# Sixteen block turns on VectorE in place of two transposes on TensorE, for ten of eleven gated FFN pieces

## The diff under test

In each feed-forward stage, pieces 0 to 9 of both tiles are no longer transposed by TensorE. VectorE turns each right after it has made it, by 16 operations: each reads 32 partitions and two strips of 32 columns and writes the two turned blocks into one quarter of the partitions of a new 128x256 area of `Z` (`moved`), in the order quarter, half, row. ScalarE's `f_hi` and VectorE's `f_lo` read `moved` in place of PSUM, for tile 0 one step later than before; `f_hi` now also waits by itself until the down product of the piece before has been done. The eleventh piece is turned by TensorE as before.

```diff
...
@@ -277,6 +284,12 @@
         bgate = Z[:, 8192:10240]
 
 
+        MOVED = 2760
+
+        def moved(t):
+            return Z[:, MOVED + FC * t:MOVED + FC * t + FC].rearrange("p (q k s) -> p k q s", q=4, k=2)
+
+
         loaded = [sem(f"loaded{i}") for i in range(R)]
         hi_done, split_done = sem("hi_done"), sem("split_done")
         done = two("done")
@@ -299,6 +312,7 @@
         xsq, xsum, xrs = two("xsq"), two("xsum"), two("xrs")
 
         silu, fm, tf, fhi, flo = two("silu"), two("fm"), two("tf"), two("fhi"), two("flo")
+        blocked = two("blocked")
 
         lat_out, pfree, kvo = two("lat_out"), two("pfree"), two("kvo")
         lsq, lsum, lrs, lnorm = two("lsq"), two("lsum"), two("lrs"), two("lnorm")
@@ -770,23 +784,30 @@
                 l, e = divmod(F - LAYERS, 2)
                 return s_f22(l) if e else s_f21(l)
 
-            def f_hi_out(t, F, j):
-                act.wait_ge(tf[t], NJ * F + j + 1)
-                nc.scalar.activation(f_buf(j, t)[0], T(t, 256).rearrange("p (k s) -> p k s", k=2), ACT.Copy
+            def f_hi_out(t, F, j, g0):
+                if j == NJ - 1:
+                    act.wait_ge(tf[t], F + 1)
+                    nc.scalar.activation(f_buf(j, t)[0], T(t, 256).rearrange("p (k s) -> p k s", k=2), ACT.Copy
+                                         ).then_inc(fhi[t], 1)
+                    return
+                act.wait_ge(blocked[t], (NJ - 1) * F + j + 1)
+                if j:
+
+                    act.wait_ge(done[t], used(g0 + dn_unit(j - 1)))
+                nc.scalar.activation(f_buf(j, t)[0].rearrange("p k (q s) -> p k q s", q=4), moved(t), ACT.Copy
                                      ).then_inc(fhi[t], 1)
 
             def ffn_step(t, F, i, g0):
                 if i == 1:
                     gate_silu(t, F, 0, g0)
-                elif (t, i) == (0, 2):
-                    f_hi_out(0, F, 0)
                 elif i % 3 == 0 and 3 <= i <= 30:
+                    if i == 3:
+                        f_hi_out(t, F, 0, g0)
                     gate_silu(t, F, i // 3, g0)
-                elif t == 0 and i % 3 == 1 and 4 <= i <= 31:
-                    f_hi_out(0, F, i // 3)
-                    f_hi_out(1, F, i // 3 - 1)
-                elif (t, i) == (1, NFFN - 2):
-                    f_hi_out(1, F, NJ - 1)
+                elif i % 3 == 2 and 5 <= i <= 29:
+                    f_hi_out(t, F, i // 3, g0)
+                elif i == NFFN - 2:
+                    f_hi_out(t, F, NJ - 1, g0)
 
             def swiglu(F, g0):
                 for k in range(2, NFFN - 1):
@@ -1226,24 +1247,41 @@
                 V.scalar_tensor_tensor(out=ffn[:, t, :], in0=gu_bank(t, j)[:, FC:2 * FC], scalar=rsx[:, t:t + 1],
                                        in1=gate[:, t, :], op0=ALU.mult, op1=ALU.mult).then_inc(fm[t], 1)
 
+            def turn_blocks(t, F, j):
+
+                dve.wait_ge(fm[t], NJ * F + j + 1)
+                for q in range(4):
+                    for b in range(4):
+                        c0 = MOVED + FC * t + 64 * q
+                        src = ffn[32 * q:32 * q + 32, t, :].rearrange("p (k b c) -> p b k c", k=2, b=4)[:, b]
+                        ins = V.transpose(Z[32 * b:32 * b + 32, c0:c0 + 64].rearrange("p (k s) -> p k s", k=2), src)
+                ins.then_inc(blocked[t], 1)
+
             def f_low(t, F, j):
                 dve.wait_ge(fhi[t], NJ * F + j + 1)
                 hi_, lo_ = f_buf(j, t)
-                V.tensor_tensor(lo_, T(t, 256).rearrange("p (k s) -> p k s", k=2), hi_.bitcast(F32), ALU.subtract
-                                ).then_inc(flo[t], 1)
+                if j == NJ - 1:
+                    V.tensor_tensor(lo_, T(t, 256).rearrange("p (k s) -> p k s", k=2), hi_.bitcast(F32), ALU.subtract
+                                    ).then_inc(flo[t], 1)
+                else:
+                    quarters = "p k (q s) -> p k q s"
+                    V.tensor_tensor(lo_.rearrange(quarters, q=4), moved(t), hi_.bitcast(F32).rearrange(quarters, q=4),
+                                    ALU.subtract).then_inc(flo[t], 1)
 
             def ffn_step(t, F, i):
                 if i == 1:
                     mult(t, F, 0)
-                elif (t, i) == (0, 2):
-                    f_low(0, F, 0)
+                    turn_blocks(t, F, 0)
                 elif i % 3 == 0 and 3 <= i <= 30:
+                    if i == 3:
+                        f_low(t, F, 0)
                     mult(t, F, i // 3)
-                elif t == 0 and i % 3 == 1 and 4 <= i <= 31:
-                    f_low(0, F, i // 3)
-                    f_low(1, F, i // 3 - 1)
-                elif (t, i) == (1, NFFN - 2):
-                    f_low(1, F, NJ - 1)
+                    if i < 30:
+                        turn_blocks(t, F, i // 3)
+                elif i % 3 == 2 and 5 <= i <= 29:
+                    f_low(t, F, i // 3)
+                elif i == NFFN - 2:
+                    f_low(t, F, NJ - 1)
 
             def swiglu(F, g0, between=None):
                 for k in range(2, NFFN - 1):
@@ -1762,20 +1800,20 @@
             for l in range(LAYERS):
                 s, g0 = s_mix1(l), base1(l) + FFN1
                 hooks = mixing1(l)
-                boundary(s, g0 - 1, *hooks, lambda: mult(0, f_1(l), 0))
+                boundary(s, g0 - 1, *hooks, lambda: ffn_step(0, f_1(l), 1))
                 swiglu(f_1(l), g0, bands if l == 0 else None)
                 if l + 1 < LAYERS:
                     end_of_ffn(s_ffn1(l), f_1(l), g0, nothing)
                 else:
-                    end_of_ffn(s_ffn1(l), f_1(l), g0, lambda: mult(0, f_21(0), 0))
+                    end_of_ffn(s_ffn1(l), f_1(l), g0, lambda: ffn_step(0, f_21(0), 1))
             for l in range(LAYERS):
                 swiglu(f_21(l), base2(l))
                 end_of_ffn(s_f21(l), f_21(l), base2(l), nothing)
                 mixing2(l)
                 g0 = mixer2(l) + 37
-                boundary(s_mix2(l), g0 - 1, nothing, nothing, nothing, nothing, lambda: mult(0, f_22(l), 0))
+                boundary(s_mix2(l), g0 - 1, nothing, nothing, nothing, nothing, lambda: ffn_step(0, f_22(l), 1))
                 swiglu(f_22(l), g0)
-                end_of_ffn(s_f22(l), f_22(l), g0, lambda: mult(0, f_21(l + 1), 0))
+                end_of_ffn(s_f22(l), f_22(l), g0, lambda: ffn_step(0, f_21(l + 1), 1))
 
         @block.tensor
         def _(pe):
@@ -1874,16 +1912,12 @@
                         gate_up(t, 0, i, middle)
                     elif i < 4:
                         gate_up(t, 1, i - 2, middle)
-                        if (t, i) == (0, 2):
-                            turn_f(0, 0)
                     elif i == NFFN - 1:
                         last_down(t)
                     elif i % 3 == 1:
                         down(t, i // 3 - 1, middle)
-                        if t == 0:
-                            turn_f(0, i // 3)
-
-                            turn_f(1, i // 3 - 1)
+                        if (t, i) == (0, NFFN - 2):
+                            turn_f(0, NJ - 1)
                     else:
                         gate_up(t, (i + 1) // 3, (i + 1) % 3, middle)
 
```

More of the change, by code:

```diff
@@ L115, in f_22, with ffn_base @@
     return LAYERS + 2 * l + 1
+def ffn_base(F):
+    if F < LAYERS:
+        return base1(F) + FFN1
+    l, e = divmod(F - LAYERS, 2)
+    return mixer2(l) + 37 if e else base2(l)
 def gu_unit(j, h):
```

## What the kernel has to compute

```python
D_MODEL, SEQ, DEPTH = 1024, 256, 2
D_FF_2 = 2816          # D_FF of the first block is 2816 too

def swiglu(h, w_gate_up, w_down):
    gu = h @ w_gate_up
    g, u = jnp.split(gu, 2, axis=-1)
    return (jax.nn.silu(g) * u) @ w_down
...
        f = jax.nn.silu(jnp.einsum('bsd,df->bsf', h, w_gate[l])) * jnp.einsum('bsd,df->bsf', h, w_up[l])
        f = jnp.einsum('bsf,fd->bsd', f, w_down[l])
...
        x = x + 0.5 * rms_norm(swiglu(rms_norm(x, ffn1_pre[l]), ffn1_w_gate_up[l], ffn1_w_down[l]), ffn1_post[l])
```

## Baseline

| what | value |
|---|---|
| median of three runs | 1812.62 us (1811.68 to 1812.63) |
| the profiled execution | 1811.79 us, its span 1810.1 us |
| TensorE matmul (PE) busy | 1797.6 us, 99% of the span |
| VectorE (DVE) busy | 1104.2 us, 61%, 1444 instructions |
| ScalarE (ACT) busy | 912.0 us, 50% |
| low parts of weights, `wlo`, 128x1024 (DVE) | 608 of 1.214 us, 715.4 us |
| gate times up, `inner`, 128x256 (DVE) | 120 of 0.480 us, 57.6 us |
| low half of a turned piece, `f_lo` (DVE) | 126 of 0.416 us, 47.4 us |
| transposes of gated pieces (PE) | 264, 0.272 us recorded each |
| chain that ended last | PE 99% |
| granted TensorE clock | 0.9 or more of full speed in all 40 slices |

### One profiled run, no edit

How to read it: one execution, slowest core, us unless ns; L and a number is a source line. 1 busy time by engine, 2 the same in 40 slices (tenths; PEclk the granted TensorE clock), 3 DMA queues, 4 the chain that set the end, 5 groups by cost and what they waited for, 6 DMA issues and landing times.

```text
span 1810.1 us, 21875 instructions
## 1 busy us (share of the span) xinstructions
PE 1797.6 (99%) x8663; PEld 1506.0 (83%) x8663; DVE 1104.2 (61%) x1444; ACT 912.0 (50%) x1382; POOL 95.8 (5%) x209
## 2 busy tenths in 40 slices
PE   8999999999999999999999999999999999999998
PEld 7888888888888888888888888888888888888887
DVE  8867655876555665556666755565555566575554
ACT  6655444665444544445454544454444545454443
POOL 4001000201000010001000100001000100010000
PEclk9999999999999999999999999999999999999999
DMA  7335555633555565556555565557555655555552
GB/s 260 125 109 186 187 190 182 178 126 117 188 187 193 176 223 191 189 187 208 177 182 191 165 205 187 186 165 238 188 189 186 209 169 180 192 175 192 186 187 92
DMA packets 221462, 327.80 MB, mean 181 GB/s; under 512 B 10576, under 2 KB 156528, under 8 KB 221104
## 3 DMA queue, kind: packets, MB, share of 16 engines
q1 hardware_dynamic: 218880, 318.64, 54.1%
q0 software_dynamic: 2176, 7.75, 1.3%
q10 hardware_dynamic: 304, 0.01, 0.0%
HBM read 325.31 MB, written 1.05 MB: 180 GB/s over the span
## 4 chain that ended last, share of the span: by engine, by line
PE 99%; DMA 0%; DVE 0%; ACT 0%; issue 0%; DVEq 0%; POOLq 0%; SPq 0%; POOL 0%; ACTq 0%
PE Dp L1785 18%; PE Dp L1787 18%; PE Dp L1786 18%; PE Gp L1785 12%; PE Gp L1787 12%; PE Gp L1786 12%; PE Tp L1844 2%; PE Gp L1976 1%; PE Tp L1967 1%; PE Dp L2000 1%; PE Gp L1800 0%; PE Tp L1800 0%; PE Gp L1988 0%; PE Tp L2000 0%; PE Dp L1976 0%; DMA raw<-in_w_in 0%
## 5 line engine op out<-in xcount | busy, mean ns | idle before, releaser
L1124 DVE TENSOR_TENSOR wlo<-raw,whi 128x1024 fp32r<-128x1024 f32 (+1 forms) x608 | 715.4, 1214 | 467.5 <-ACT whi L668 467.2
L668 ACT ACTIVATE whi<-raw 128x1024 fp32r<-128x1024 f32 (+1 forms) x608 | 607.8, 1046 | 435.4 <-PE Dp L1787 292.4
L1785 PE MATMUL Gp<-whi,a_hi 128*128 128x512 f32 x960 | 379.6, 395 | 0.0
L1787 PE MATMUL Gp<-whi,a_lo 128*128 128x512 f32 x960 | 374.3, 390 | 0.0
L1786 PE MATMUL Gp<-wlo,a_hi 128*128 128x512 f32 x960 | 373.5, 389 | 0.0
L1785 PE MATMUL Dp<-whi,a_hi 128*128 128x512 f32 (+2 forms) x768 | 293.8, 383 | 3.2 <-DVE a_lo L1189 3.0
L1787 PE MATMUL Dp<-whi,a_lo 128*128 128x512 f32 (+2 forms) x768 | 288.1, 375 | 0.0
L1786 PE MATMUL Dp<-wlo,a_hi 128*128 128x512 f32 (+2 forms) x768 | 287.6, 374 | 0.0
L1787 PEld LDWEIGHTS Gp<-whi,a_lo 128*128 128x128 f32 x960 | 180.2, 188 | 38.5
L1786 PEld LDWEIGHTS Gp<-wlo,a_hi 128*128 128x128 f32 x960 | 180.5, 188 | 35.9
L1785 PEld LDWEIGHTS Gp<-whi,a_hi 128*128 128x128 f32 x960 | 180.3, 188 | 35.4
(11 more groups left out here) (260 smaller groups left out, 1536.4 us busy)
## 6 DMA issues: line engine op xcount, KB each, us to landing
raw<-in_ffn_w_gate_up SPq DMA_DIRECT2D x176, 512.0 KB, 4.7
raw<-in_w_in SPq DMA_DIRECT2D x132, 512.0 KB, 4.7
raw<-in_ffn_w_down SPq DMA_DIRECT2D x88, 512.0 KB, 4.4
raw<-in_w_gate SPq DMA_DIRECT2D x44, 512.0 KB, 4.0
raw<-in_w_up SPq DMA_DIRECT2D x44, 512.0 KB, 5.0
raw<-in_w_down SPq DMA_DIRECT2D x44, 512.0 KB, 4.3
raw<-in_w_out SPq DMA_DIRECT2D x16, 512.0 KB, 4.1
raw<-in_w_pool_out SPq DMA_DIRECT2D x16, 512.0 KB, 4.2
```

The costliest lines, as they stand in the source:

```text
L668: return nc.scalar.activation(whi[g % W][0:rows, c0:c0 + n], raw[g % R][0:rows, c0:c0 + n], ACT.Copy).then_inc(hi_done, 1)
L1124: return V.tensor_tensor(wlo[g % W][0:rows, c0:c0 + n], raw[g % R][0:rows, c0:c0 + n], whi[g % W][0:rows, c0:c0 + n].bitcast(F32), ALU.sub ...
L1785: mm(o, hi, wh, start=start, stop=False, skip_group_check=True)
L1787: return mm(o, lo, wh, start=False, stop=stop, skip_group_check=True)
```

## Measured

The edit cost 8.4% of the run time.

The changed kernel takes 1964.33 us (1963.75 to 1965.89, four runs) against 1812.62 us; the ratio is 1.0839, 95% interval 1.082 to 1.0858. It is 152 us slower.

What follows compares the result with a forecast made beforehand. The prediction took TensorE to bound the kernel: some 29 us of transposes removed, less 8 us lost at the starts of six stages, about 21 us net, so 1792 us, range 1784 to 1822.

Steps and rivals of the forecast that it cites:

- TensorE is the bound and is freed of some 29 us: TensorE, 99% of the chain, loses 54 groups of four transposes, six pairs and six half groups: some 29 us, all on the path.
- The groups of four: Four transposes on TensorE in a feed-forward stage, claimed to cost some 0.48 us a group; 54 such groups are taken away.
- Operations of 64 elements start 0.15 us apart, so a piece costs 2.4 us: VectorE's added turns of 32x64, sixteen a piece, were priced at 0.15 us each; two pieces fall in each period.
- VectorE comes to 14 of 16.3 us in a period: In a period of six times 2.72 us, VectorE's work was to rise from about 9 us to 14 us.
- The order leaves room for about 0.17 us a turn: Turns stand ahead of low parts of the next weights; up to about 0.17 us a turn, TensorE need not wait.
- At the starts of the stages 6 to 9 us are lost: At each of six feed-forward stage starts, late low parts were charged 1 to 1.5 us, 6 to 9 us together.
- 641.94 + 2.5 + 1.2 - 645.17: At a stage start: low part begun at 641.94, 2.5 us later, 1.2 us long, for matmuls of 645.17; claimed about 1 us late.
- The way to the other side: 0.2 us or more, near 1840 us: Turns of 0.2 us or more overrun by about 1 us in some 57 periods; with starts, near 1840 us; slower given 0.25.

## Review

### Why the prediction was wrong

The forecast was 1792 us, about 21 us faster; measured were 1964.33 us against 1812.62 us, 152 us slower. The main cause: a turn of 32x64 that writes into another quarter of the partitions than the turn before it doesn't overlap with that one, so the turns start 0.249 us apart, sixteen take 3.98 us, and they stand ahead of the low parts of weights that TensorE reads next. TensorE then waits 114 times, 141 us in all, for low parts. With the turns kept inside their quarter (sixteen in 2.52 us, the move between quarters left out) the kernel took 1793.47 us; with the turns across quarters but put behind the low parts it took 1815.93 us. It takes both, the price and the place.

- *TensorE is the bound and is freed of some 29 us.* Borne out. The transposes are gone, and where VectorE kept out of the way the gain came: with copies inside their quarter 1787.75 us, 25 us under the kernel before. The groups of four were sized well; a pair left alone costs 0.27 us, a little more than half of 0.48 us.
- *Operations of 64 elements start 0.15 us apart, so a piece costs 2.4 us.* This is the step that failed. The 0.15 us came from two elementwise operations that both work on all 128 partitions. The change's own words say what differs: each of the sixteen goes into another quarter. Measured: 0.249 us for a turn across quarters, 0.158 us inside; 0.199 us for a plain copy across, 0.126 us inside (2.01 / 16). That 0.158 us comes near 0.15 us is in part luck, as it is the mean of turns 0.13 to 0.17 us apart and, where the quarter changes, 0.20 us; what the sum had at nothing is the change of quarter. The Trainium skill, VectorE: DVE Perf Modes, section "Two Vector instructions with no wait between them", says that an operation is held until all earlier ones have finished when its input or its output starts in another quadrant (a quarter of the partitions) than the last one's. The traces agree: with a new quarter for every operation the sixteen starts are 0.249 us apart at a record of 0.236 us, and with a new quarter at each fourth they overlap.
- *VectorE comes to 14 of 16.3 us in a period.* At the measured price it is 16.35 us, by the kernel with the turns behind the low parts, which from the second stage on still kept up with TensorE in the middle of a stage. Load alone did not cost the 152 us: with the turns moved back, 148 us of them were gone.
- *The order leaves room for about 0.17 us a turn.* Borne out as far as the runs show: the room lies between 0.158 and 0.199 us. At 0.158 us TensorE waited 5.5 us for low parts in the matmuls on gate and up weights, in six waits, one at each start of a stage; at 0.199 us, with copies across quarters, it waited 45.0 us in 114 waits and the kernel took 1859.57 us; at 0.249 us it waited 141 us and the kernel took 1964.33 us. And with equal load, turning only tile 0, which has more room, took 1821.83 us, and only tile 1, which has least, 1873.94 us.
- *At the starts of the stages 6 to 9 us are lost.* About right near the price that was assumed: with turns inside their quarter TensorE waited for low parts once at each start, 5.5 us in all, and the kernel took 1793.47 us, some 10 us over 1812.62 - 29. The low part of weights that TensorE reads at a start was put about 1 us late; the times that the sum names give 641.94 + 2.5 + 1.2 - 645.17 = 0.5 us, and the six waits were 0.9 us on the mean, so its size was partly luck. At the real price there were two waits at each start, 31 us in all, and the starts cost some 49 us.
- *The way to the other side: 0.2 us or more, near 1840 us.* The right mechanism, held for the less likely case and too small. Its own terms (1 us in each of 57 periods, 8 us at the starts), 1812.62 - 29 + 57 + 8, come to 1849 us, so the 1840 us leave out the starts that they are said to hold. At 0.199 us the kernel took 1859.57 us; at 0.249 us, 1964.33 us. The reason given, that a block must be filled before it is drained, is the smaller part: turning adds 0.05 us to an operation across quarters, the change of quarter 0.09 us to a turn.

### What to carry to other kernels

Price a small operation by a row of the same kind: the same partitions, and the same change of partitions from one operation to the next; here sixteen small operations that hop between quarters cost their full length each, 3.98 us, with none of the overlap that the rows of neighbouring full-width operations show. When work is moved to an engine that is half idle, look for what stands behind it in that engine's own order and how late that may come; here 148 of 152 us were given back by moving the same turns behind the low parts, though that still brought no gain. Keep work that has time to spare behind work that the bound engine reads next.

### What the runs showed of the hardware that was not expected

Besides the price of a change of quarter (0.158 to 0.249 us for a turn, 0.126 to 0.199 us for a copy), TensorE's clock. The mean granted clock over the span is 1.000 before and 0.993 after. The stretch after the wait of 2.56 us at the start of a stage (columns: stretch, its length, busy of TensorE, weight loads, VectorE, ScalarE and GpSimd, then granted clock, DMA share and GB/s):

```profile
488.66:492.07 3.41, 3.41 (x9) 2.63 (x8) 2.45 (x3) 0.15 (x1) 0.00 (x0) 0.50 0.61 211
```

The granted clock is 0.50, which is 1.2 of 2.4 GHz, although TensorE was busy throughout this stretch and had begun again 1.2 us ahead of it. The matmuls start 0.43 us apart in it and 0.23 us apart before it. So this wait at the start of a stage was paid for a second time, by some 8 x 0.2 = 1.6 us. The span has six such stretches ahead of its end, 23.9 us in all, so at most 12 of the 152 us. Each begins within or at most 1.3 us behind one of the twelve waits of 2.30 to 2.86 us at the starts of the stages; behind the other six of these waits the clock stayed at 1.00. What decides between the two was not tested.
